# The first half's residual: turned by VectorE in blocks and moved by DMA, in place of eight TensorE transposes

### Which function is being tuned?

```python
# one layer: gMLP mixer, then the conv FFN, then a final norm
x = x + mixer_gmlp(rms_norm(x, a_norm_g), ...)
h = rms_norm(x, ffn_norm_g)
z = causal_dwconv(h @ w_up, conv_w) + conv_b      # 1024 -> 2 x 2816
g, v = split(z)
x = x + (silu(g) * v) @ w_down                    # 2816 -> 1024
return rms_norm(x, final_norm_g)
```

### What does the change do?

The eight transposes at the head of the first half are gone, and the first product of each bank starts it. In the first two panels of the half VectorE transposes `x`'s first four tiles in 32x32 blocks into a new region of scratch (`turned`). SyncE then issues 32 DMAs within SBUF, eight after each of four weight loads, which move the blocks to the partitions they belong to, in `y`'s first half. At the end of the half VectorE waits for the moves and adds the PSUM banks to `y`; ScalarE's squares and VectorE's gain then read `y` and not PSUM. The second half keeps its eight transposes. `p` counts panels in each engine's own program: SyncE's runs ahead of TensorE's by the rings.

```diff
+    BLOCK = 32
+    TURN_AT, MOVE_AT = 1, 10
...
+        turned = scratch[:, at + 2 * TOKENS:at + 2 * TOKENS + TOKENS * COLS // P].rearrange("p (m n) -> p m n", m=COLS // P)
...
     # SyncE, after the load of panel p
+                if 0 <= p - D0 - MOVE_AT < P // BLOCK:
+                    sp.wait_ge(residual_turned, COLS // P)
+                    sp.wait_ge(prod_ready, FT)
+                    a = p - D0 - MOVE_AT
+                    for b in range(P // BLOCK):
+                        for c in range(2):
+                            t0 = c * P + b * BLOCK
+                            into = y[b * BLOCK:(b + 1) * BLOCK, c, 0, :].rearrange("p (m f) -> p m f", f=P)
+                            sp.dma_start(into[:, :, a * BLOCK:(a + 1) * BLOCK],
+                                         turned[a * BLOCK:(a + 1) * BLOCK, :, t0:t0 + BLOCK]).then_inc(residual_moved, 16)
...
     # ScalarE, end of the first half
-                        nc.scalar.activation(squares[:, :], ps[:, D_BANKS[0][c], :], ACT.Square,
+                        act.wait_ge(residual_added, c + 1)
+                        nc.scalar.activation(squares[:, :], y[:, c, 0, :], ACT.Square,
                                              accum_out=ss_out[:, 0, c:c + 1]).then_inc(out_squared, 1)
...
     # VectorE
+                if 0 <= p - D0 - TURN_AT < 2:
+                    for m in range(2 * (p - D0 - TURN_AT), 2 * (p - D0 - TURN_AT) + 2):
+                        nc.vector.transpose(turned[:, m, :], x[:, m, P:CH * P]).then_inc(residual_turned, 1)
+
                 if p == D0 + DQ - 1:
+                    dve.wait_ge(w_used, p + 1)
+                    dve.wait_ge(residual_moved, 16 * 2 * (P // BLOCK) ** 2)
+                    for c in range(2):
+                        nc.vector.tensor_tensor(y[:, c, 0, :], y[:, c, 0, :], ps[:, D_BANKS[0][c], :],
+                                                ALU.add).then_inc(residual_added, 1)
...
-                        nc.vector.tensor_tensor(y[:, c, 0, :], ps[:, D_BANKS[0][c], :], g_out[:, 0:COLS],
+                        nc.vector.tensor_tensor(y[:, c, 0, :], y[:, c, 0, :], g_out[:, 0:COLS],
                                                 ALU.mult).then_inc(y_gained, 1)
...
     # TensorE
-                               weight_cols(D0 + half * DQ + q, t), False, 2 * q + t == FT - 1)
+                               weight_cols(D0 + half * DQ + q, t), half + q + t == 0, 2 * q + t == FT - 1)
...
-                for c in range(2):
-                    if half == 0:
-                        pe.wait_ge(r_wide_ready, 3)
-                    else:
-                        pe.wait_ge(tapped, 2 * UP)
+                if half == 0:
+                    pe.wait_ge(r_wide_ready, 3)
+                else:
+                    pe.wait_ge(tapped, 2 * UP)
+                for c in range(2 if half else 0):
                     for m in range(COLS // P):
                         nc.tensor.matmul(ps[:, D_BANKS[half][c], m * P:(m + 1) * P],
                                          x[:, half * (COLS // P) + m, (c + 1) * P:(c + 2) * P], ident[:, :],
                                          start=m == 0, stop=False, is_transpose=True)
```

More of the change, by code:

```diff
@@ L238, in program @@
         prod_ready = sem("prod_ready")
+        residual_turned = sem("residual_turned")
+        residual_moved = sem("residual_moved")
+        residual_added = sem("residual_added")
         half_down = sem("half_down")
```

### Where does the old version spend its time?

How to read it: one execution, slowest core, us unless ns; L and a number is a source line. 1 busy time by engine, 2 the same in 40 slices (tenths; PEclk the granted TensorE clock), 3 DMA queues, 4 the chain that set the end, 5 groups by cost and what they waited for, 6 DMA issues and landing times.

```text
span 375.9 us, 6385 instructions; the slowest of 8 cores (375.0 to 375.9 us)
## 1 busy us (share of the span) xinstructions
PE 367.5 (98%) x2526; PEld 342.4 (91%) x2526; DVE 265.7 (71%) x403; ACT 215.1 (57%) x348; POOL 37.5 (10%) x52
## 2 busy tenths in 40 slices
PE   7999999999999999999999999999999999999994
PEld 6788888899999999999999999999999998888882
DVE  2694469689676687555799999988888887455321
ACT  4862795786544544535476668666566655434413
POOL 0002103210221230101231000000000000000001
PEclk9999999999999999999999999999999999999999
DMA  7999333346667424655454556555555554454302
GB/s 163 336 311 259 149 112 112 112 169 195 189 145 201 143 83 168 207 188 188 155 184 147 169 174 214 203 195 189 195 177 175 183 197 175 168 202 174 129 0 112
DMA packets 19326, 65.29 MB, mean 174 GB/s; under 512 B 2272, under 2 KB 3424, under 8 KB 19168
## 3 DMA queue, kind: packets, MB, share of 16 engines
q1 hardware_dynamic: 19152, 64.87, 52.2%
q10 hardware_dynamic: 144, 0.01, 0.0%
HBM read 63.82 MB, written 1.05 MB: 173 GB/s over the span
## 4 chain that ended last, share of the span: by engine, by line
PE 95%; DMA 2%; issue 1%; DVE 0%; ACT 0%; SPq 0%; POOLq 0%; POOL 0%; ACTq 0%
PE ps L745 91%; DMA w_raw<-weights 2%; PE ps L793 2%; PE ps L794 1%; PE ps L920 0%; PE ps L769 0%; PE ps L775 0%; DVE scratch L691 0%; DVE w_lo L557 0%; ACT w_hi L345 0%; POOLq L69 0%; POOL r_out L698 0%; ACT scratch L388 0%; SPq L269 0%; SPq L262 0%
## 5 line engine op out<-in xcount | busy, mean ns | idle before, releaser
L447 DVE TENSOR_TENSOR w_lo<-w_raw,w_hi 128x1024 fp32r<-128x1024 f32 x112 | 139.1, 1243 | 71.1 <-ACT w_hi L301 70.4
L301 ACT ACTIVATE w_hi<-w_raw 128x1024 fp32r<-128x1024 f32 x112 | 118.0, 1055 | 98.6 <-PE ps L745 97.1
L745 PE MATMUL ps<-operand_a,w_hi 128*128 128x258 f32 x768 | 138.5, 282 | 0.2 <-ACT scratch L388 0.2
L745 PEld LDWEIGHTS ps<-operand_a,w_hi 128*128 128x128 f32 x768 | 119.0, 189 | 0.4 <-ACT scratch L388 0.4
L745 PE MATMUL ps<-operand_a,w_lo 128*128 128x258 f32 x384 | 108.8, 283 | 0.0
L745 PE MATMUL ps<-operand_b,w_hi 128*128 128x258 f32 x448 | 82.3, 285 | 0.0
L745 PEld LDWEIGHTS ps<-operand_a,w_lo 128*128 128x128 f32 x384 | 72.5, 189 | 0.0
L745 PEld LDWEIGHTS ps<-operand_b,w_hi 128*128 128x128 f32 x448 | 69.3, 189 | 0.1
L745 PE MATMUL ps<-operand_b,w_lo 128*128 128x258 f32 x224 | 63.2, 282 | 0.0
L745 PE MATMUL ps<-w_hi,operand_a 128*128 128x512 f32 x186 | 59.1, 396 | 1.3 <-DVE w_lo L557 1.3
L745 PE MATMUL ps<-w_hi,operand_c 128*128 128x512 f32 x176 | 55.7, 395 | 0.0
(11 more groups left out here) (88 smaller groups left out, 295.7 us busy)
## 6 DMA issues: line engine op xcount, KB each, us to landing
w_raw<-weights SPq DMA_DIRECT2D x112, 512.0 KB, 4.4
x<-x_t SPq DMA_DIRECT2D x8, 192.0 KB, 7.7
w_raw<-weights SPq DMA_DIRECT2D x4, 256.0 KB, 7.0
row<-v_bias SPq DMA_DIRECT2D x1, 1024.0 KB, 9.1
out<-scratch SPq DMA_DIRECT2D x4, 256.0 KB, 2.5
b_s<-gate_bias SPq DMA_DIRECT2D x1, 520.0 KB, 12.1
row<-out_gain SPq DMA_DIRECT2D x1, 512.0 KB, 8.2
ws<-gate_w SPq DMA_DIRECT2D x1, 256.0 KB, 8.9
```

The lines of the kernel that those rows point to most:

```text
L301: nc.scalar.activation(w_hi[:, p % SPLIT, :], w_raw[:, p % RAW, :], ACT.Copy).then_inc(w_hi_ready, 1)
L447: nc.vector.tensor_tensor(w_lo[:, p % SPLIT, :], w_raw[:, p % RAW, :], w_hi[:, p % SPLIT, :].bitcast(f32), ALU.subtract).then_inc(w_ready, 1)
L745: mm = nc.tensor.matmul(out_ap, left[l], right[r], start=first and n == 0, stop=last and n == 2)
```

### What were the times without the change?

| | |
|---|---|
| median of 3 runs | 377.88 us (377.82 to 394.89) |
| profiled execution | 377.58 us, span 375.9 us |
| cores' spans | 375.0 to 375.9 us |
| TensorE busy (matmul) | 367.5 us, 98% of the span |
| VectorE, ScalarE, GpSimd busy | 265.7, 215.1, 37.5 us |
| DMA | 64.87 MB on SyncE's queue, 52.2% of 16 engines' span |
| chain that ended last | TensorE 95% |

### What was predicted before the run?

The prediction took TensorE to bound the first half of the down-projection, with all added work off the path. It subtracted only the eight transposes: 377.88 - 0.79 = 377.1 us, range 376.2 to 378.8 us.

### What happened to the run time?

The edit cost 1.7% of the run time.

| | before | after |
|---|---|---|
| median | 377.88 us (first three runs) | 384.82 us (four runs, one of them 399.22; the other three 383.67 to 385.75) |
| ratio to before | | 1.0174, 95% interval 1.0103 to 1.0246 |
| cores' spans in the profile | 375.0 to 375.9 us | 377.5 to 381.9 us |
| TensorE's waits after 306 us, by core | none | 1.8 to 5.2 us |

In some executions, of the kernel before too, the cores of one die or of both run at a lower clock and the time is 394 us or more; the ratios, and the times and cores that readings rest on, leave these out.

What follows compares the result with a forecast made beforehand.

Steps and rivals of the forecast that it cites:

- TensorE sets the pace, splits and loads are ahead: First half of the down-projection: TensorE has 95% of the chain's span; ScalarE's weight split waits 30.0 us for it.
- The eight transposes cost 0.79 us, not 8 x 273 ns: Head of the down-projection: the removed transposes overlap, holding TensorE 0.79 us, the whole possible gain, all on the path.
- VectorE's added work fits: Block transposes (about 2 us over two panels) and two 0.68 us adds fit; VectorE works 1.23 of 2.79 us a panel.
- SyncE needs 2.95 us a panel, eight moves at 328 ns and a load: SyncE's issues beside the first half's panels: 2.95 us, claimed to be hardly over the 2.79 us panel period.
- The moves are issued four panels, 11 us or more, before the end of the half: Moves go out some 11 us or more before VectorE's wait at the half's end; about four split panels remain afterwards.
- The rings cover what is left: Weight loads in the first half: each lands in 4.4 us, with two rings of four panels ahead of use.
- The small packets find idle DMA time: The moves' 4096 packets of 128 B should use DMA time that is half idle.
- The strongest way to the other side: Packets at 164 ns take 42 us of all 16 engines, delaying weight loads: some 390 us; slower by over 2%: 0.05.

### Why was the prediction wrong?

The main cause of the slowdown is SyncE's instruction line. The 32 moves (the small DMAs that bring the turned blocks to their partitions) are issued on the same engine as the weight loads. In a row each holds SyncE for 0.60 us and the next starts 0.645 us after it began. So the load of panel `D0+14`, the 15th of the 22 of the down-projection, went out at 342.57 us instead of 329.96 us, and TensorE stood 5.2 us for that panel on the slowest core. With the same bytes in 16 moves the kernel took 377.19 us, 0.9985 of the kernel before (0.9964 to 1.0006: the loss is gone, a gain is not clear of noise); with 32 it took 383.67 to 385.75 us. With no moves it took 376.9 us, and the kernel before 377.65 us beside it.

Step by step:

- *TensorE sets the pace, splits and loads are ahead.* Right for the kernel before, where from 306 us on ScalarE's splits waited 30.0 us for TensorE and for no load. It ceased to hold once loads went out 12.6 us late.
- *The eight transposes cost 0.79 us, not 8 x 273 ns.* Right: with the moves left out, and VectorE's block transposes and adds kept, the kernel was 0.75 us faster than before (376.9 against 377.65 us).
- *VectorE's added work fits.* Right: a block transpose of 128x256 took 0.42 us, an add of 128x512 0.68 us, and without the moves no engine held TensorE up. It fitted more closely than the reading said: the 1.23 us a panel was read from late panels, and where the block transposes ran (310 to 320 us) VectorE was busy 7.41 of 10 us before and 9.14 after.
- *SyncE needs 2.95 us a panel, eight moves at 328 ns and a load.* This step failed. 328 ns was what a weight load's issue took when SyncE had been idle before it. In a row an issue took 0.60 us, the loads between the moves too (0.59 us), so that eight moves and a load held SyncE for 5.8 to 6.5 us. Against a panel of 2.8 us that is 3 us or more too much per panel, four times over. "Hardly over the period" should have read "twice the period".
- *The moves are issued four panels, 11 us or more, before the end of the half.* This failed with the step before it: the first went out at 319.09 us, the last at 341.92 us, 4.5 us after TensorE had begun the second half (337.45 us). VectorE did not stand for them only because it was later still, behind the split of the late panel.
- *The rings cover what is left.* They cover a small delay and not this one. With 16 moves the load of `D0+14` went out at 334.12 us, 4.2 us late, and TensorE waited for nothing; with 32 it was 12.6 us late. Then the landing counts too: where that load landed in 4.0 us TensorE stood 1.8 us, and on the slowest core, where it took 7.1 us, 5.2 us.
- *The small packets find idle DMA time.* Borne out as to the main cause: 4096 packets of 128 B in 16 moves cost nothing (377.19 us), and a quarter of the packets in 32 moves still cost 4.1 us (381.76 against 377.65 us). Nor were the DMA engines short of time: while the 32 moves went out (319 to 343 us) they were busy 0.46 of it, and 0.50 before. The strongest way to the other side was thus named with the right victim, late weight loads, and the wrong mechanism, slow packets instead of slow issues; so the range, which ended at 378.8 us, left no room for the loss.
- *Not in the sum at all:* the clock. Behind its stop of 5.2 us TensorE ran 3.6 us at a granted clock of 0.50, the 1.2 GHz level, which cost another 1.7 us.

Rows that speak against 328 ns were in the trace of before, at its start, where SyncE issues DMAs in a row (timeline of SyncE):

```profile
1.71 0.42 SPq L270 DMA_DIRECT2D w_raw<-weights  x1
2.17 0.43 SPq L262 DMA_DIRECT2D x<-x_t  x1
2.65 0.43 SPq L269 DMA_DIRECT2D w_raw<-weights  x1
...
7.16 0.60 SPq L274 DMA_DIRECT2D w_raw<-weights  x1
7.80 0.62 SPq L277 DMA_DIRECT2D par<-params  x1
8.46 0.58 SPq L262 DMA_DIRECT2D x<-x_t  x1
```

In a row these took 0.42 to 0.62 us and not 0.328 (two left out between them took 1.93 and 1.08 us), and started 0.46 to 0.66 us apart. At that, 32 moves and 4 loads are an estimated 17 to 24 us of SyncE, in a stretch where TensorE uses four panels, 11 us. The upper end gives the load some 12.6 us late that was measured; the lower end, some 5 us late, is near the 4.2 us that the rings covered, so these rows alone left the outcome open.

The Trainium skill says in "DMA: Bandwidth & Descriptors", section "Rules for kernel authors", that many small transfers should be coalesced into large ones. The runs agree: 32 moves of 16 KB cost 6 to 7 us, 16 moves of 32 KB nothing that could be measured. The Trainium skill says in "Perfetto Trace Analysis", section "DMA Instruction — HWDGE (DVE, Sync)", that the reported length of a DMA instruction is the wait for the descriptor generator, its use and the sequencer's own semaphore step, and leaves the moving of the data out. The landing times fit that (a move landed 2.1 us after its issue, which took 0.60 us); whether it is this wait that makes issues in a row longer, no run here separates.

Spreading the moves over eight panels (382.47 us) mended the loads and not the time: the last move then went out at 346 us, VectorE stood 8.4 us at its wait for it, and the splits behind that wait came late. With the wait put six panels later as well, the kernel took 376.85 us.

### What carries over to other kernels?

A DMA has a price on the engine that issues it (here 0.575 to 0.601 us for 4 to 32 KB), and is to be costed by issues that follow one another, not by issues between which the engine was idle. Before small DMAs are put into the line that also feeds the kernel, count issues times that price against the period of the loop; if it is over, merge them, and let both the loads and whoever waits for the moves have slack for the backlog. A saving of 0.8 us is soon outweighed when what pays for it can stop the engine that sets the pace; here the stop of 5.2 us cost another 1.7 us of clock.

### What was not expected of the hardware?

- An issue took 0.575, 0.601 and 0.595 us for 32, 128 and 256 runs of 128 B (median of the slowest core): nearly flat. The weight loads issued among the moves took 0.56 to 0.60 us too, against 0.328 us with SyncE idle before them.
- Every kernel with moves had one long issue (1.3, 1.7, 2.2, 2.4 and 2.8 us on the slowest cores), each in the group of moves between 324 and 331 us, which came out longer than the others. Its cause stays open.
- The load of `D0+14` went out within 1.1 us on all cores in the change (341.5 to 342.6 us), yet TensorE's waits were 1.8 to 5.2 us: the load landed after 4.0 us at best (core 3) and 7.1 us on core 2, there in a stretch where the late loads went out in a row (DMA share 0.89). By and large TensorE stood longer where it landed later; why it landed later on some cores was not tried by itself.
